# Decay weights spread over two chunks, and other work moved in order, in an fp32 kernel of two mixer blocks and a mixture of experts

### What does this kernel compute?

```python
# block 1, per layer
proj = rms_norm(x, norm1_g) @ w_in            # q k v o and gates i f of the mLSTM, q k v of the attention
gi, gf = mi + gate_i_b, log_sigmoid(mf + gate_f_b)
qk = silu(centred_depthwise_conv(concat(mq, mk), conv_w))
# mLSTM in both directions: scores * exp(dmat - m_t), divided by max(|den|, exp(-m_t))
# dmat = b_t - b_s + li_s under a causal mask, m_t its running maximum
x = x + concat(y_m, dilated_attention(rope(aq), rope(ak), av)) @ w_out
x = x + relu(rms_norm(x, norm2_g) @ w_up) ** 2 @ w_down
# block 2, per layer
proj = x @ w_in                               # gm_u gm_v q k v g a_lr
out_a = gelu(gm_u) * (w_s @ layer_norm(gelu(gm_v)) + b_s)
out_b = rms(gated_linear_attention(q, k, v, log_a)) * silu(g)
x = layer_norm(ALPHA * x + concat(out_a, out_b) @ w_out)
x = layer_norm(ALPHA * x + ffn(x))            # layer 0: swiglu; layer 1: top 2 of 8 experts
```

### What was edited?

- In block 1 the TensorE products of `decays` move from step (4, 0) to (2, 4), and the eight `weights` from the eight steps of chunk 4 to steps (3,0), (3,2), (3,4), (3,7), (4,0), (4,3), (4,5), (4,7). ScalarE's `decay_weights`, VectorE's copy into `small`, and the `high` calls between them move to match.
- VectorE's copy of the gates into `g16t` now stands ahead of the low part of unit 3, not behind it.
- VectorE's wait for the second half of `x` moves from its start to just ahead of the squares of `rms(r1, y)`.
- The warm-up ahead of the first product has 6 rounds in its second batch, not 5.
- In block 2 the `high` and `low` parts around the output product are reordered, and `spatial` moves from step (4, 4) to (4, 3).
- One ScalarE table load moves behind a `high` call.

```diff
@@ ScalarE, block 1
                 evict(qk[:, 0, 0:512])
-                high(10)
-                evict(qk[:, 0, 512:1024])
-                high(11)
                 act.wait_ge(*me.next(s.am_made))
                 act.activation(small[:, 96:112], small[:, 80:96], ACT.Exp, scale=-1.0).then_inc(*me.up(s.em_made))
-                for n in range(4):
-                    decay_weights(n)
+                decay_weights(0)
+                high(9)
+                decay_weights(1)
+                high(10)
+                decay_weights(2)
+                decay_weights(3)
+                evict(qk[:, 0, 512:1024])
+                high(11)
+                decay_weights(4)
                 high(12)
-                for n in range(4, 7):
-                    decay_weights(n)
+                decay_weights(5)
+                decay_weights(6)
                 head_exp(0)
                 decay_weights(7)
@@ ScalarE, block 2
                 evict_both(gu, ACT.Gelu)
-                high(u0 + 12)
+                high(u0 + 13)
                 evict_both(sg2, ACT.Silu)
-                high(u0 + 13)
                 high_t(x_hi, 0, 2, PC2["gout"])
                 root_table()
...
-                    if tt == 0:
-                        high(u0 + 14)
                 root(8, False)
+                high(u0 + 15)
                 high_t(x_hi, 4, 2, PC2["gout"] + 4)
                 high(u0 + 16)
...
+                    high(u0 + 33 + 2)
                     root_table()
-                    high(u0 + 33 + 2)
@@ VectorE, start and block 1
-            dve.wait_ge(x_landed[1], 16)
             dve.wait_ge(s.ones_set.sem, 1)
...
+                for half in range(2):
+                    dve.wait_ge(x_landed[half], 32 - 16 * half)
                 rms(r1, y).then_inc(*me.up(s.r_made))
...
-                low(4)
+                low(3)
                 dve.wait_ge(*me.next(s.small_full))
                 dve.tensor_copy(g16t[:, :], bank[6][0:16, 0:S]).then_inc(*me.up(s.small_copied))
+                low(4)
                 evict(aqk[:, 1, 0:512])
...
                 low(8)
+                dve.wait_ge(*me.next(s.am_full))
+                dve.tensor_copy(small[:, 64:96], bank[7][:, 0:32]).then_inc(*me.up(s.am_made))
                 evict(qk[:, 1, 0:512])
...
                 low(11)
-                dve.wait_ge(*me.next(s.am_full))
-                dve.tensor_copy(small[:, 64:96], bank[7][:, 0:32]).then_inc(*me.up(s.am_made))
                 channels(1)
@@ VectorE, block 2
-                low(u0 + 11)
+                low(u0 + 13)
                 low_t(x_hi, x_lo, 0, 2, PC2["gout"])
-                low(u0 + 12)
...
                 gated(0)
-                low(u0 + 13)
                 dve.wait_ge(*me.next(s.lin_squared))
...
+                low(u0 + 14)
                 low_t(x_hi, x_lo, 4, 2, PC2["gout"] + 4)
                 low(u0 + 16)
@@ TensorE
+            W_STEPS = [(3, 0), (3, 2), (3, 4), (3, 7), (4, 0), (4, 3), (4, 5), (4, 7)]
...
-                if (c, kt) == (4, 0):
+                if (c, kt) == (2, 4):
+                    decays()
+                if (c, kt) == (3, 0):
                     pe.wait_ge(const_landed, 32)
                     pe.wait_ge(s.masks_made.sem, 1)
-                    decays()
...
-                if c == 4:
-                    weights(kt)
+                if (c, kt) in W_STEPS:
+                    weights(W_STEPS.index((c, kt)))
...
                     turn_x(0)
-                    raise_clock(5)
+                    raise_clock(6)
...
-                before.update({(1, 3): decays2, (3, 0): scores2, (3, 5): updates, (4, 4): spatial})
+                before.update({(1, 3): decays2, (3, 0): scores2, (3, 5): updates, (4, 3): spatial})
```

More of the change, by code:

```diff
@@ L850, in _ @@
                 evict(qk[:, 0, 0:512])
+                act.wait_ge(*me.next(s.am_made))
+                act.activation(small[:, 96:112], small[:, 80:96], ACT.Exp, scale=-1.0).then_inc(*me.up(s.em_made))
+                decay_weights(0)
+                high(9)
+                decay_weights(1)
                 high(10)
+                decay_weights(2)
+                decay_weights(3)
                 evict(qk[:, 0, 512:1024])
                 high(11)
-                act.wait_ge(*me.next(s.am_made))
-                act.activation(small[:, 96:112], small[:, 80:96], ACT.Exp, scale=-1.0).then_inc(*me.up(s.em_made))
-                for n in range(4):
-                    decay_weights(n)
+                decay_weights(4)
                 high(12)
-                for n in range(4, 7):
-                    decay_weights(n)
+                decay_weights(5)
+                decay_weights(6)
                 head_exp(0)
```

### What does the profiler show before the change?

The page is one execution under the profiler, slowest core; times in us unless marked ns, Lnnn a source line. Parts: engine busy times, 40 slices in busy tenths (PEclk is TensorE's granted clock), DMA queues, the critical chain, the costliest instruction groups (busy, mean ns, idle before and its releaser), DMA issues.

```text
span 2107.2 us, 24498 instructions
## 1 busy us (share of the span) xinstructions
PE 2072.4 (98%) x9878; PEld 1715.8 (81%) x9878; DVE 1602.9 (76%) x1598; ACT 1197.6 (57%) x1075; POOL 86.4 (4%) x79
## 2 busy tenths in 40 slices
PE   8999999999999999999999999999999999999996
PEld 7788888888888787887878888888888888888885
DVE  6587644787645776546779989888898988888897
ACT  5444543454444454443547767676776767677674
POOL 1400000500000101001000000000000000000000
PEclk9999999999999999999999999999999999999998
DMA  6324455324555446554459899898999989899894
GB/s 244 104 96 169 178 189 190 140 100 144 195 187 183 160 157 216 183 189 168 159 180 355 343 370 370 335 377 318 391 352 361 369 336 377 316 394 359 353 368 177
DMA packets 76486, 535.08 MB, mean 254 GB/s; under 512 B 8641, under 2 KB 8801, under 8 KB 12753
## 3 DMA queue, kind: packets, MB, share of 16 engines
q1 hardware_dynamic: 73952, 525.43, 65.8%
q0 software_dynamic: 2416, 8.02, 1.2%
HBM read 532.37 MB, written 1.05 MB: 253 GB/s over the span
## 4 chain that ended last, share of the span: by engine, by line
PE 93%; DVE 5%; ACT 1%; issue 1%; DMA 0%; SPq 0%; DVEq 0%; ACTq 0%
PE bank L2636 15%; PE bank L2638 15%; PE bank L2637 14%; PE bank L2036 13%; PE bank L2038 13%; PE bank L2037 13%; PE bank L2110 2%; DVE w_lo L1064 2%; PE bank L2148 2%; PE bank L2134 1%; PE bank L2303 1%; PE bank L2275 1%; DVE x_lo L1102 1%; PE bank L2520 0%; DMA x<-in_x 0%
## 5 line engine op out<-in xcount | busy, mean ns | idle before, releaser
L1064 DVE TENSOR_TENSOR w_lo<-raw,w_hi 128x2048 fp32r<-128x2048 f32 x497 | 1122.0, 2295 | 206.4 <-ACT w_hi L681 205.9
L681 ACT ACTIVATE w_hi<-raw 128x2048 fp32r<-128x2048 f32 x497 | 924.0, 1911 | 131.4 <-PE bank L2038 84.9
L2036 PE MATMUL bank<-w_hi,x_hi 128*128 128x512 f32 x944 | 378.0, 400 | 8.4 <-DVE x_lo L1197 3.8
L2038 PE MATMUL bank<-w_lo,x_hi 128*128 128x512 f32 x944 | 369.9, 392 | 0.0
L2037 PE MATMUL bank<-w_hi,x_lo 128*128 128x512 f32 x944 | 368.9, 391 | 0.0
L2636 PE MATMUL bank<-w_hi,xe_hi 128*128 128x512 f32 x896 | 353.5, 395 | 0.0
L2638 PE MATMUL bank<-w_lo,xe_hi 128*128 128x512 f32 x896 | 349.5, 390 | 0.0
L2637 PE MATMUL bank<-w_hi,xe_lo 128*128 128x512 f32 x896 | 348.8, 389 | 0.0
L2036 PEld LDWEIGHTS bank<-w_hi,x_hi 128*128 128x128 f32 x944 | 178.2, 189 | 46.2 <-issue 7.1
L2038 PEld LDWEIGHTS bank<-w_lo,x_hi 128*128 128x128 f32 x944 | 177.9, 188 | 38.4
L2037 PEld LDWEIGHTS bank<-w_hi,x_lo 128*128 128x128 f32 x944 | 178.3, 189 | 33.6
(11 more groups left out here) (338 smaller groups left out, 1861.4 us busy)
## 6 DMA issues: line engine op xcount, KB each, us to landing
raw<-in_weights SPq DMA_DIRECT2D x497, 1024.0 KB, 4.9
raw<-in_weights SPq DMA_DIRECT2D x8, 256.0 KB, 6.8
x<-in_x SPq DMA_DIRECT2D x2, 512.0 KB, 6.0
gb<-in_ln_mix_g POOLq DMA_DIRECT2D x2, 512.0 KB, 4.0
gb<-in_ln_mix_b POOLq DMA_DIRECT2D x2, 512.0 KB, 6.1
gb<-in_ln_ffn_g POOLq DMA_DIRECT2D x2, 512.0 KB, 4.2
gb<-in_ln_ffn_b POOLq DMA_DIRECT2D x2, 512.0 KB, 5.9
out_x<-x SPq DMA_DIRECT2D x2, 512.0 KB, 3.1
```

The costliest lines, as they stand in the source:

```text
L681: act.activation(w_hi[splits.slot(body, step, k)][:, :], raw[slot][:, :], ACT.Copy).then_inc(*me.up(s.hi_made))
L1064: dve.tensor_tensor(w_lo[slot][:, :], raw[slot][:, :], w_hi[high][:, :].bitcast(F32), ALU.subtract)\
L2036: pe.matmul(out, hi[:, place, rows], w_hi[high][:, cols], start=first, stop=False)
L2038: mm = pe.matmul(out, hi[:, place, rows], w_lo[low][:, cols], start=False, stop=last)
```

### What were the times without the change?

| | |
|---|---|
| median of 3 runs | 2105.18 us (2104.47 to 2108.23) |
| the profiled execution | 2109.01 us, span 2107.2 us |
| TensorE matmul busy | 2072.4 us, 98% of the span |
| VectorE busy | 1602.9 us, 76% |
| ScalarE busy | 1197.6 us, 57% |
| mean DMA rate | 254 GB/s |
| TensorE on the chain that ended last | 93% |
| VectorE on it | 5% |

### What was predicted before the run?

TensorE, busy 98% of the span, was taken to bound the kernel; 3.8 + 1.4 + 2.0 + 3.1 = 10.3 us off 2105.2 us gave 2094.9 us. Predicted: 2095 us, 8 times in 10 between 2089.5 and 2101.5 us.

### Faster or slower?

New time over old: 0.9961, so close to no change.

| | median | range | runs |
|---|---|---|---|
| before | 2108.23 us | 2104.47 to 2115.68 us | 11 |
| after | 2100.09 us | 2099.33 to 2102.24 us | 11 |

The ratio is 0.9961, with a 95% interval of 0.9949 to 0.9973: the kernel is faster by 0.39%, or 8.1 us by the medians. The eleven runs of before include the three of 2105.18 us that stood ahead of the prediction. The second thing to see in the table is the width: 11.2 us before, 2.9 us after. The chips differ little: in the three series of runs the lowest time of the kernel before was 2104.47, 2104.46 and 2104.66 us.

What follows compares the result with a forecast made beforehand.

Steps and rivals of the forecast that it cites:

- the start: Kernel start: without the wait for x's second half VectorE begins some 3.5 us earlier and TensorE's clock stays higher; 3.8 us.
- The gates' copy: Block 1: copying the gates ahead of a low part removes TensorE's 0.82 us wait in layer 0, similar in layer 1; 1.4 us.
- The expected stand for x's second half: Kernel start: TensorE would stand briefly for the second half of x, which it transposes after one slab; no separate size.
- Block 2's output in layer 0: Block 2, layer 0: one 2.2 us low part of three moves ahead of the output's additions; about 2 us won.
- The decay weights: Block 1: spreading the decay weights leaves TensorE's work as it is; no cost was given.
- The clock behind the decay weights: Layer 0, 68 to 80 us: clock 0.57 loses 5.2 us; spread tiny products lower it less often; 3.1 us at 6 in 10.

### Why was the prediction right, and which of its terms were off?

The main cause of the measured outcome is the start: VectorE no longer waits for the second half of x before the first half's work. With that wait put back and the warm-up at five rounds again, all else as in the kernel after, the kernel takes 2104.28 us and not 2100.09 us, so 4.2 us of the 8.1 us are the start's. How much of it is the sixth round's was not run. The traces show that the wait decides when the first product starts, and that the longer warm-up ends some 0.5 us later and so shortens the pause too. The order of block 2, put back alone, costs 2.7 us. The gates' copy is worth 1.2 us by the two traces and was not run alone. These three make 8.1 us, so by the medians nothing is left for the spread of the decay weights: with the weights packed again the median is 2100.3 us. The parts were not measured in all combinations, so this sum is a check and no proof.

The forecast was 10.3 us off a median of 2105.2 us in three runs. Over eleven runs that kernel's median is 2108.2 us, so there are two errors: the forecast gain was 2.2 us too large beside the measured 8.1 us, and the forecast time of 2095 us, which started from the lower median, was 5 us too low. The mechanisms of the start, the gates' copy and block 2 were right. That the total came as near is in part luck: a gain of 1.4 us that was in no term stands against a term of 3.1 us that brought almost nothing at the median. Term by term:

- The start, forecast at 3.8 us: the traces show 3.35 us and the kernel without it 4.19 us. The mechanism was as forecast, a shorter idle (1.25 us, before 3.66 us) and the clock that stays up behind it. Before, the granted clock was 0.61 from 13.0 to 17.4 us, after a pause of 3.66 us; it is 1.00 now. VectorE was forecast to begin some 3.5 us earlier and began 1.87 us earlier (9.80 us, before 11.67 us), since ScalarE, which it now follows, began at 8.83 us and not at 7.27 us. In both kernels ScalarE is released by the transfer of the gates' weights, and in all traces but that of the kernel before it began between 8.29 and 8.85 us. The pause of 3.66 us was likewise the shortest of the four traces with the old start; the others had 4.01 to 4.68 us. That fits the 4.19 us of the run against the 3.35 us of the pair of traces. The expected stand for x's second half did not come. In the Trainium skill, the page "TensorE: Matmul & The Clock Gate", section Part 1: The HAM clock gate, has the clock at one of two levels, 1.2 or 2.4 GHz, by how busy the engine has been; by that rule the longer pause is paid for twice, and the trace agrees: 1.86 us by the later first product, 1.49 us by the slower products behind it.
- The gates' copy, forecast at 1.4 us: 1.2 us by the landmarks of the two traces. Its waits before were 0.82 us in layer 0 and 0.53 us in layer 1, and both are gone. With the earlier start a wait of 0.46 us for w_lo came ahead of the place in layer 0. In the trace with only the old start put back, which has neither wait, the way from the second slab to the gates' transposition is 0.89 us shorter than before (14.35 us, before 15.24 us), so the copy's own worth is about 1.5 us.
- Block 2's output in layer 0, forecast at 2.0 us: 1.45 us. The additions come one low part earlier, but the wait of 0.68 us behind them grew to 0.96 us, since the second token's addition (788.55 us) stands on VectorE behind the first token's work, up to its x_lo at 787.94 us.
- The table load that moved behind the high parts was in no term of the forecast, and won 1.4 us. ScalarE's first of four high parts stood behind a table load of 1.28 us, and TensorE waited 1.09 us for w_lo there; with the high parts first the wait is gone. The Trainium skill, page "ScalarE: Activation LUTs", section What ACT_TABLE_LOAD costs, gives about 1283 ns for such a load; the trace agrees, with 1.28 us.
- The decay weights: the forecast said "Spreading the decay weights leaves TensorE's work as it is", and gave 3.1 us for the clock alone. This is the step that failed. In layer 1, where the clock was full in both profiled executions, the stretch became 1.29 us longer. Of it 0.58 us is the new wait for the copy of the conv inputs. VectorE does that copy behind a low part (2.29 us from 412.18 us) whose high part ScalarE now makes later. The rest, 0.71 us, fits an estimate: small work now breaks the stream of large products at 14 steps and not at 9, and in the profile after one such break costs some 0.15 us (0.09 us ahead of the small products at 71.44 us, 0.06 us in the first large one at 72.66 us), so 5 x 0.15 = 0.75 us.
- The clock behind the decay weights: the forecast priced the fall at 0.43 x 12 = 5.2 us and took 3.1 us as likely gain. The stretch of layer 0 was 4.57 us longer than the same stretch of layer 1 with full clock, so 5.2 us was somewhat too much. In the kernel after the fall did not go but became short, and cost 1.62 us. That is 3.0 us won between the two profiled executions, and for this pair the size was right. Over many executions it is another matter. With the weights packed in the kernel after, the times run from 2097.41 to 2109.25 us, mean 2102.33 us; spread, from 2099.33 to 2102.24 us, mean 2100.28 us. The differences, 2.1 us of the mean and 0.2 us of the median, are both within the noise of eleven and twelve runs; the narrower range is not. In the kernel before, the spread alone made no difference (ratio 0.9998, interval 0.9982 to 1.0015).

What brings the fall is shown by where it goes. `decays` are 16 products of 4x4. In the kernel before they ran at 66.1 to 68.0 us and the clock fell at 68; moved to 49.6 us, with the weights, it fell at 53 us; in the kernel after they run at 45 us and it falls at 48 us. With the new start and the weights packed behind them, the clock stayed at half until 81 us and 8.5 us were lost, and 5.1 us more in layer 1. So it was not the idle start that brought the fall.

How long it lasts is shown by seven traces, each with two layers. With the weights spread, four kernels, a fall stood behind `decays` in four of eight layers, and each time 1.7 us were lost, counted as missing clock times length. With the weights packed right behind `decays`, three kernels, it stood in five of six layers, with 1.7, 3.4, 5.1, 5.2 and 8.5 us. So in these traces the spread keeps short a fall that can be long. Whether it also makes it rarer, as the forecast had it, so few layers do not tell.

Why one execution has the fall and the next not is open. In the Trainium skill, the page "TensorE: Matmul & The Clock Gate", section Part 1: The HAM clock gate, has the gate judge by time that runs freely of the kernel's start; by that rule the same products would be met differently from run to run. The runs agree in that the kernels with the weights right behind `decays` scatter over 8 to 18 us and the spread ones over 1.8 to 3.0 us, but none of them isolates it.

Packed weights also seem able to hold the clock down alone. With only `decays` moved ahead, layer 1 had two falls, one behind `decays` and one over the weights, and the kernel took 2116.36 us; but there a wait of 1.40 us stood ahead of the weights, so the two are not told apart.

### What carries over to other kernels?

- A wait placed at the head of an engine's list holds all that is behind it. Put it directly ahead of its first reader. On the first products of this kernel it was paid again in the clock, with 1.49 us beside the 1.86 us of the later start.
- When the median of a kernel seems to gain, look at the scatter too. To price one part of a change, take it out of the variant with the narrower times: that measured 4.2 and 2.7 us clearly, where putting the start alone into the scattered kernel left an interval that reached 1.0001.
- Small products slipped between large ones aren't free: count the breaks in the stream and follow which copy or low part moves behind which. Moving a producer without its reader's copy cost 1.4 us in each layer.

### What did the runs show of the hardware that was not expected?

- TensorE's clock falls to half while the profile shows the engine 100% busy: at 65 to 73 us in the packed kernel, busy 8.00 of 8.00 us, clock 0.50. Busy time in the profile does not tell that the clock is safe; tiny products count as busy there.
- The fall can hold through full-size products with small ones between them: 10.0 us at 0.51 in layer 1 of the packed kernel, with the weights at each slab. In another kernel with the weights packed it was short: 0.51 at 66 to 69 us, and 0.88 as the mean of 66 to 80 us.
- The same kernel gave 2104.46 and 2122.74 us on one chip within one series, with a mean granted clock of 0.996 and 0.987: 0.009 of a span of 2100 us is 19 us by an estimate, which is about the whole difference of 18.3 us.
